# Hybrid decoder block on eight cores: the attention step moved ahead of own-bank waits and reordered, low queries on 128 rows, weighed x in pairs

## The edit

In `side`, the score of step k is issued ahead of the turn of step k-2. The list of steps begins one unit sooner, in V 7, and ends with X 0. For own blocks the call of `side`, and with it the attention step, stands ahead of the waits for the block's bank and inputs. The low queries are multiplied with all 128 rows of the stacked keys, where 64 rows were used. The copy of the four value banks is shared: banks 0 and 2 on VectorE, 1 and 3 on ScalarE. The splits of keys 2 and 3 go from V 7 and mb2 0 to mb2 1 and mb2 4. Units X, I and pb are reordered, and `weigh_x` runs for both halves of an X unit in a row.

```diff
--- before.py
+++ after.py
@@ -97,12 +97,11 @@
             rest = rest[between[q]:]
     assert not rest
     stream += [(b, q) for b in AFTER_ROUNDS for q in range(8)]
-    for d in range(DT):
-        if d % 2 == 0:
-            stream.append(("X", d // 2))
-        stream.append(("I", d))
-        if d < 12:
-            stream.append((FILLERS[d // 4], d % 4))
+    for e in range(DT // 2):
+        stream += [("X", e), ("I", 2 * e)]
+        if e < 6:
+            stream += [(FILLERS[e // 2], 2 * (e % 2)), (FILLERS[e // 2], 2 * (e % 2) + 1)]
+        stream.append(("I", 2 * e + 1))
     order = FILLERS[3:] + LATE + [f"o{j}" for j in range(4)]
     for j in range(FB):
         order += [f"g{j}", f"u{j}"]
@@ -150,11 +149,11 @@
 STEPS = 2 * PAIRS
 
 STEP_AT = {place: n for n, place in enumerate(
-    [("mb1", 6), ("mb1", 7)] + [(b, q) for b in AFTER_ROUNDS for q in range(8)] + [("X", 0), ("X", 0, 1)])}
+    [("V", 7), ("mb1", 6), ("mb1", 7)] + [(b, q) for b in AFTER_ROUNDS for q in range(8)] + [("X", 0)])}
 
 PARTS = ["cmp0", "cmp1", "q"]
 
-SPLIT_AT = {("V", 4): "k0", ("V", 5): "q", ("V", 6): "k1", ("V", 7): "k2", ("mb2", 0): "k3"}
+SPLIT_AT = {("V", 4): "k0", ("V", 5): "q", ("V", 6): "k1", ("mb2", 1): "k2", ("mb2", 4): "k3"}
 
 DECAYED_AT, SIGMOID_AT = ("mb2", 2), ("I", 1)
 PARTS_AT = [("mb2", 4), ("mb2", 5), ("mb2", 6), ("mb2", 7)]
@@ -355,8 +354,8 @@
             "own_f_ready", "ln_done", "px_ready", "dec_done", "qk_ready", "lev_done", "att_taken", "eb_ready", "qe_ready"))
         krot_done, k_ready, kh_ready, ks_ready = sem("krot_done"), sem("k_ready"), sem("keys_hi_ready"), sem("keys_parts_ready")
         cs_done, cmax_ready, cexp_done, pc_ready = (sem(n) for n in ("cs_done", "cmax_ready", "cexp_done", "pc_ready"))
-        s_done, max_ready, exp_done, p_ready, v_done_first, v_done, o_ready, v_ready = (sem(n) for n in (
-            "s_done", "max_ready", "exp_done", "p_ready", "v_done_first", "v_done", "o_ready", "v_ready"))
+        s_done, max_ready, exp_done, p_ready, v_done_first, v_done, o_ready = (sem(n) for n in (
+            "s_done", "max_ready", "exp_done", "p_ready", "v_done_first", "v_done", "o_ready"))
         ostd_ready, ot_ready, ot_turned, oa_ready, sm_ready = (
             sem(n) for n in ("ostd_ready", "ot_ready", "ot_turned", "oa_ready", "merge_gates_ready"))
         late_out, late_turned, late_taken, m_ready = (sem(n) for n in (
@@ -541,7 +540,6 @@
             def score(k):
                 hp, b = k // 2, k % 2
                 kv = hp // 2
-                hi_rows = slice(DH * b, DH * b + DH)
 
                 pe_.wait_ge(parts_lo, PARTS.index("q") + 1)
                 pe_.wait_ge(ks_ready, kv + 1)
@@ -553,7 +551,7 @@
                 mm(ps[:, 6, :], identb[:], maskb[:], True, False)
 
                 mm(ps[:, 6, :], flat(QH[hp // 4][:, 2 * (hp % 4):2 * (hp % 4) + 2, :]), KS[b][kv][:], False, False)
-                mm(ps[:, 6, :], flat(QL[hi_rows, 2 * hp:2 * hp + 2, :]), KS[b][kv][hi_rows, :], False, True).then_inc(s_done, 1)
+                mm(ps[:, 6, :], flat(QL[:, 2 * hp:2 * hp + 2, :]), KS[b][kv][:], False, True).then_inc(s_done, 1)
 
             def turn_probs(k):
                 turn_slot()
@@ -570,7 +568,7 @@
 
                 pe_.wait_ge(turn_taken, prob_turn_no[k])
                 if k == 0:
-                    pe_.wait_ge(v_ready, 1)
+                    pe_.wait_ge(pre_taken, 20)
                 if b == 0:
 
                     pe_.wait_ge(o_ready, hp)
@@ -744,11 +742,11 @@
                 if k is not None:
                     if 0 <= k - VALUE_LAG < STEPS:
                         weigh_values(k - VALUE_LAG)
+                    if k < STEPS:
+                        score(k)
                     if 0 <= k - TURN_LAG < STEPS:
                         turn_probs(k - TURN_LAG)
                         prob_turn_no[k - TURN_LAG] = turns[0]
-                    if k < STEPS:
-                        score(k)
                 if here == (*DECAYED_AT, 0):
                     past()
                 if here == ("pa0", 0, 0):
@@ -895,7 +893,6 @@
 
             def own_whole(u, name, q, tokens, bank, last_q):
 
-                side(name, q, 0)
                 pe_.wait_ge(landed[slot_of[u]], 16 * use_of[u])
                 for j in range(2):
                     done = mm(ps[OWN * j:OWN * (j + 1), bank, :], tokens[:, 2 * q + j, :],
@@ -928,6 +925,7 @@
                     all_tokens(u, name, q)
                 elif name in OWN_BLOCKS:
                     n = OWN_BLOCKS.index(name)
+                    side(name, q, 0)
                     if name == "qa0":
                         pe_.wait_ge(xo_ready, q + 1)
                     if q == 0:
@@ -936,34 +934,28 @@
                         if name == "pb0" and q == 0:
                             pe_.wait_ge(o_ready, PAIRS)
                         own_whole(u, name, q, OBF, OWN_BANK[name], 3)
-                        d = 4 * FILLERS.index(name) + q
-                        if d < 12:
-                            weigh_x(d + 2)
                     else:
                         own_whole(u, name, q, XO, 4, 7)
                 elif name == "X":
-                    if q == 0:
-                        side(name, 0, 0)
-                        weigh_x(0)
-                        side(name, 0, 1)
-                        weigh_x(1)
+                    side(name, q, 0)
+                    weigh_x(2 * q)
+                    weigh_x(2 * q + 1)
                 elif name == "I":
                     side(name, q, 0)
                     project(u, q)
-                    if q >= 12 and q + 2 < DT:
-                        weigh_x(q + 2)
                 elif name in ("w1k", "w1v"):
                     hidden_cmp(u, ("w1k", "w1v").index(name), q)
                 elif name in LATE:
                     n = LATE.index(name)
+                    side(name, q, 0)
                     if name == "pa0" and q == 0:
-                        side(name, 0, 0)
                         pe_.wait_ge(oa_ready, 1)
                     if q == 0 and n >= 2:
                         pe_.wait_ge(late_out, n - 1)
-                    own_whole(u, "first" if (name, q) == ("pa0", 0) else name, q, OAF, n % 2, 3)
+                    own_whole(u, name, q, OAF, n % 2, 3)
                 elif name[0] == "o":
                     j = int(name[1])
+                    side(name, q, 0)
                     if j == 0 and q == 0:
                         pe_.wait_ge(turn_taken, turns[0])
                         pe_.wait_ge(own_taken, len(OWN_BLOCKS))
@@ -974,8 +966,7 @@
                     own_whole(u, name, q, MS, 4 + j % 2, 7)
                 elif name[0] in "gu":
                     j = int(name[1:])
-                    if name == "g0" and q == 0:
-                        side(name, 0, 0)
+                    side(name, q, 0)
                     if j == 0 and name[0] == "g" and q % 2 == 0:
                         pe_.wait_ge(hg_ready, q // 2 + 1)
                     if q == 0:
@@ -987,12 +978,10 @@
                         else:
                             pe_.wait_ge(gate_out if name[0] == "g" else up_out, j - 1)
                     bank = 4 * (j % 2) + (name[0] == "u")
-                    if (name, q) == ("g0", 0):
-                        own_whole(u, "first", q, XF, bank, 7)
-                    else:
-                        own_whole(u, name, q, XF, bank, 7)
+                    own_whole(u, name, q, XF, bank, 7)
                 else:
                     j = int(name[1])
+                    side(name, q, 0)
                     if q == 0:
                         if j == 0:
                             pe_.wait_ge(gate_out, FB)
@@ -1250,6 +1239,11 @@
                             take_probs(k - TURN_LAG)
                         if k < STEPS:
                             exponentiate(k)
+                if here == ("V", 7):
+                    act.wait_ge(bank_done, 3 * ROUND_NAMES.index("V") + 2)
+                    act_fn(Vb[:, 1].rearrange("p a b c -> p (a b c)"), ps[:, 1, :], ACT.Identity, scale=rt[:, 1:2]).then_inc(pre_taken, 1)
+                    act.wait_ge(unit_done, AT["V", 7] + 1)
+                    act_fn(Vb[:, 3].rearrange("p a b c -> p (a b c)"), ps[:, 3, :], ACT.Identity, scale=rt[:, 3:4]).then_inc(pre_taken, 1)
                 if name in OWN_BLOCKS and q == n_units(name) - 1:
                     take_own(name)
                 if here in SPLIT_AT:
@@ -1260,11 +1254,9 @@
                         round_keys(int(what[1]))
                 if here in PARTS_AT:
                     round_att(PARTS_AT.index(here))
-                if here == ("X", 0):
-                    take_weighed(0)
-                    take_weighed(1)
-                if name == "I" and q + 2 < DT:
-                    take_weighed(q + 2)
+                if name == "X":
+                    take_weighed(2 * q)
+                    take_weighed(2 * q + 1)
                 if here == SIGMOID_AT:
 
                     act.drain()
```

(10 more changed lines are left out.)

## What the kernel has to compute

```python
# D_MODEL 2048, SEQ 512, B_HEADS 16, B_KV_HEADS 4, head dim 64, D_FF 5632, float32
def hybrid_mixer(xn, w_in, ...):
    proj = xn @ w_in
    (qa, fa, ia, ga, qb, kc, vc, ks, vs, kw, vw, nsa_g, merge_a, merge_b) = jnp.split(proj, offsets, axis=-1)
    oa = hgrn2_mixer(qa, fa, ia, ga, lb)           # gated linear recurrence, 8 heads
    oa = (rms-normed oa * a_norm_g) * jax.nn.silu(ga)
    ya = oa @ w_proj_a
    ob = nsa_mixer(qb, kc, vc, ks, vs, kw, vw, ...)
    yb = ob @ w_proj_b
    merged = jax.nn.sigmoid(merge_a) * ya + jax.nn.sigmoid(merge_b) * yb
    return merged @ w_out

# nsa_mixer, for each block of queries: three attentions, gated and added
    p_c = masked_softmax(q . k_cmp * scale);  o_cmp = p_c . v_cmp
    p_s = masked_softmax(q . k_selected * scale); o_slc = p_s . v_selected
    p_w = masked_softmax(q . k_window * scale);   o_win = p_w . v_window
    o = gc[..., 0:1] * o_cmp + gc[..., 1:2] * o_slc + gc[..., 2:3] * o_win

def reference(...):
    mix = hybrid_mixer(rms_norm(h, pre_mix_g[l]), ...)
    h = h + rms_norm(mix, post_mix_g[l])
    ff = (jax.nn.silu(h_n @ w_gate) * (h_n @ w_up)) @ w_down
    h = h + rms_norm(ff, post_ffn_g[l])
```

## Where the time went without the edit

| quantity | value |
|---|---|
| time, median of 3 runs | 1014.23 us (992.93 to 1064.47) |
| time of the profiled execution | 994.15 us |
| span of its slowest core | 992.3 us |
| spans of the eight cores | 981.7 to 992.3 us |
| PE busy | 875.1 us, 88% |
| DVE busy | 242.3 us, 24% |
| ACT busy | 206.7 us, 21% |
| chain that ended last | PE 59%, DMA 36%, DVE 2%, ACT 1%, issue 1% |
| HBM over the span | 278 GB/s |

### One profiled run, no edit

One profiled execution on the slowest core, in us unless ns is written; L12 is line 12 of the kernel. 1 busy time (PEld: TensorE's weight loads), 2 busy tenths in 40 slices (PEclk: granted clock), 3 DMA queues, 4 the chain that ended last, 5 costly groups with the idle time before them and its releaser, 6 DMA issues.

```text
span 992.3 us, 11325 instructions; the slowest of 8 cores (981.7 to 992.3 us)
## 1 busy us (share of the span) xinstructions
PE 875.1 (88%) x4467; PEld 446.6 (45%) x4475; DVE 242.3 (24%) x418; ACT 206.7 (21%) x336; POOL 28.7 (3%) x29
## 2 busy tenths in 40 slices
PE   9999999999999989899999999877777777666765
PEld 7666865656566755466654343222221112111110
DVE  5756334224454533520111020000000000000001
ACT  4533431221322223534221230000000001000000
POOL 5400000000000000000000000000000000000000
PEclk9999999999999998999999989999999999999998
DMA  8966566778775569659979999999999999999995
GB/s 277 321 195 211 188 221 243 287 256 291 262 246 172 170 219 317 229 172 315 333 214 319 320 337 318 336 323 332 326 330 325 328 318 335 321 335 315 328 327 169
DMA packets 76836, 277.36 MB, mean 280 GB/s; under 512 B 8800, under 2 KB 8848, under 8 KB 76720
## 3 DMA queue, kind: packets, MB, share of 16 engines
q1 hardware_dynamic: 76064, 274.38, 83.6%
q0 software_dynamic: 720, 2.26, 0.9%
HBM read 275.03 MB, written 0.52 MB: 278 GB/s over the span
## 4 chain that ended last, share of the span: by engine, by line
PE 59%; DMA 36%; DVE 2%; ACT 1%; issue 1%; SPq 0%; DVEq 0%; ACTq 0%
PE ps L513 57%; DMA w_raw<-in_w 36%; PE ps L562 1%; DVE w_lo L1371 0%; DVE negmax L1496 0%; ACT w_hi L1024 0%; DVE values L1636 0%; DVE probs L1506 0%; DVEq L1366 0%; DVE y L1779 0%; SPq L435 0%; ACT probs L1093 0%; ACT own_out L1060 0%; ACT junk L1168 0%; SPq L446 0%
## 5 line engine op out<-in xcount | busy, mean ns | idle before, releaser
L513 PE MATMUL ps<-w_raw,h_gained 128*64 128x512 f32 x704 | 182.7, 622 | 52.4 <-DMA w_raw<-in_w 51.8
L513 PE MATMUL ps<-w_raw,hidden 128*64 128x512 f32 x352 | 97.0, 626 | 43.0 <-DMA w_raw<-in_w 42.0
L513 PEld LDWEIGHTS ps<-w_raw,h_gained 128*64 128x64 f32 x704 | 40.2, 137 | 176.1 <-DMA w_raw<-in_w 123.4
L1371 DVE TENSOR_TENSOR w_lo<-w_raw,w_hi 128x1024 fp32r<-128x1024 f32 x55 | 72.1, 1313 | 178.8 <-ACT w_hi L1024 178.6
L513 PE MATMUL ps<-w_raw,own_x 128*64 128x512 f32 x448 | 109.6, 613 | 0.0
L513 PE MATMUL ps<-x_hi,w_hi 128*128 128x512 f32 x256 | 103.6, 408 | 1.2 <-DVE w_lo L1371 0.7
L513 PE MATMUL ps<-x_lo,w_hi 128*128 128x512 f32 x256 | 99.1, 391 | 0.0
L513 PE MATMUL ps<-x_hi,w_lo 128*128 128x512 f32 x256 | 98.9, 390 | 0.0
L1024 ACT ACTIVATE w_hi<-w_raw 128x1024 fp32r<-128x1024 f32 x55 | 58.2, 1058 | 139.3 <-DMA w_raw<-in_w 113.4
L513 PEld LDWEIGHTS ps<-w_raw,hidden 128*64 128x64 f32 x352 | 18.7, 136 | 118.7 <-DMA w_raw<-in_w 96.8
L513 PEld LDWEIGHTS ps<-x_hi,w_hi 128*128 128x128 f32 x256 | 48.0, 188 | 28.4 <-issue 15.1
(11 more groups left out here) (288 smaller groups left out, 862.1 us busy)
## 6 DMA issues: line engine op xcount, KB each, us to landing
w_raw<-in_w SPq DMA_DIRECT2D x503, 512.0 KB, 18.6
w_raw<-in_x_tok SPq DMA_DIRECT2D x8, 512.0 KB, 12.1
x_in<-in_x_t SPq DMA_DIRECT2D x7, 512.0 KB, 12.3
x_in<-in_x_t SPq DMA_DIRECT2D x2, 256.0 KB, 5.4
w_raw<-in_w SPq DMA_DIRECT2D x2, 256.0 KB, 5.7
cmp_in_k<-cmp_in_k POOLq DMA_DIRECT2D x2, 256.0 KB, 4.7
cmp_in_v<-cmp_in_v POOLq DMA_DIRECT2D x2, 256.0 KB, 6.1
rope_k<-in_rope_k POOLq DMA_DIRECT2D x1, 512.0 KB, 6.2
```

Source lines behind the costliest of these rows:

```text
L513: return nc.tensor.matmul(o, l, r, start=start, stop=stop, skip_group_check=True)
L1371: tt(low[r][:], raw[r][:], whi[p][:].bitcast(F32), SUB).then_inc(lo_ready, 1)
```

## Expected

TensorE was taken to set the pace from 362 to 433 us, the weight stream from 510 us on; waits 6, clock 2.5, low queries 1.5 and pairs 1 sum to 11 of 994 us; forecast 984 us, range 974 to 1005.

## Timing with the edit

The edit saved 1.2% of the run time.

| quantity | before | after |
|---|---|---|
| time, median | 1004.82 us (992.93 to 1064.47, 4 runs) | 982.4 us (981.95 to 985.32, 4 runs) |
| ratio, after to before | | 0.9883, 95% interval 0.9859 to 0.9908 |
| time of the profiled execution | 994.15 us | 982.24 us |
| spans of the cores | 981.7 to 992.3 us | 973.5 to 980.5 us |
| span, mean of eight cores | 988.15 us | 976.38 us |

The ratio leaves out disturbed executions, which is why it is nearer to 1 than the two medians are. The change makes the kernel 1.2% faster; the forecast was 984 us and 1.1%.

The account below looks back on a forecast made before the run.

Parts of the forecast that it names:

- The time saved reaches the end: Attention steps, 362 to 433 us: time saved there should reach the end, as the DMA has idle room to catch up.
- Waits: TensorE's idle time from 362 to 433 us: 6 of 7.9 us would go, by score order, earlier first step and own-bank waits.
- The step that failed: Attention steps: score ahead of turn gives VectorE a whole score more to deliver weighed probabilities, whose waits were 3.1 us.
- Clock: Behind the first-exponential gap, 370 to 380 us, granted clock 0.54: about 4 us over two steps, of which 2.5 counted.
- Low queries: Scores of the attention steps: 128 rows may shorten 0.44 us to the next matmul by 0.1 in 16 steps, 1.5 us.
- Pairs: Weighed x in pairs: estimated to save 0.1 us of switching in each of 8 pairs, counted as 1 us.
- The feared side: First score in V 7 or pairs: TensorE waits anew for ScalarE, clock falls; 8 us lost against 5 gained, 997 us.

## Afterwards

### Why the time and the direction came out as forecast, and the terms did not

**Main cause.** TensorE's products follow each other faster in the changed kernel, and it waits a little less. The stretch from the transposes of the compressed probabilities (V 6) to those of the recurrence's output (pa0) became 10.5 us shorter on the mean of eight cores, 165.25 to 154.73 us, and time of TensorE saved there arrives at the end in full. 8.8 of the 10.5 us are busy time of TensorE (157.30 to 148.52) and 1.7 are idle time (7.95 to 6.21). The largest part is the low queries on 128 rows: with 64 rows, the weights were loaded only as the product ahead ran out, and putting the 64 rows back alone cost 3.6 us.

On cores whose clock stayed at 1.00 the stretch went from 163.9 to 154.3 us, and those 9.6 us divide cleanly: 3.5 are busy time in the attention steps (72.4 to 68.9), 2.7 idle time there (8.9 to 6.2), and 3.4 busy time in the stage behind them, where x is weighed (82.6 to 79.2). The clock is worth another 1.0 on the mean of eight cores.

With the parts put back one at a time, the mean stretch grew by 3.6 us for the low queries on 64 rows, 2.7 for the late first step, 2.4 for x not in pairs, 2.2 for the turn ahead of the score and 0.1 for the waits ahead of the step. The sum, 10.9 us, is near the 10.5, but in part by luck, since the clock fell on a different number of cores in each run. On cores at 1.00 the five give 4.0, 2.3, 2.6, 2.5 and 0.5, together 11.8 where 9.6 were gained. The low queries and the order of score and turn overlap. The two products of the 16 scores took 15.0 us in the kernel before and 11.8 in the changed one with the turn put first again, so 128 rows save 3.2 us in that order (the transposes take 7.9 in both); with the score first they save 5.3, in the products and in the transposes behind them. No two parts were put back together.

**The time saved reaches the end: right, and shown.** The forecast argued that weights bound the kernel from 510 us on (DMA share 0.99), and that before that the DMA waits for buffers that TensorE frees. With 10.98 us of idle products added to the changed kernel's TensorE at the head of this weighing stage, the kernel took 985.71 us and the kernel before 985.59 (ratio 1.0014, 0.9988 to 1.0039). The time behind the stretch stayed at 463.69 us, beside 463.63 on the same chip without them. TensorE's own waits agree on the bound but not on its place: on the changed kernel's slowest core it never waits for weights from 500 to 615 us, where it is busy nearly throughout (102.24 of the last 105 us), and from 615 us on it does for 89.3 us in all:

```profile
PE ps L512 <- DMA w_raw<-in_w: 89.3, 170, 1.5
```

Between before and after the spans shrank by 11.8 us, 10.5 of them in the stretch and 1.6 behind it, less 0.3 by which the stretch began later; what made those 1.6 us is open.

**Waits, forecast 6 of 7.9 us: too large, 1.7 came on the mean, 2.7 on cores at 1.00.** The step that failed is that one order of score and turn removes waits. The two orders wait for different things. With the turn first, TensorE waits for VectorE's weighed probabilities, 5.8 us when this alone was put back; with the score first, it waits for ScalarE's exponential, since the next score needs the bank that the exponential reads, 4.2 us. Score first wins by 1.8 us of idle time, not by all of it. Calling the step ahead of the own-bank waits gave 0.1 us on the mean and 0.5 on cores at 1.00. With this put back, 1.9 us of waits for own_out appeared, and those for the exponential and for the copy of ob shrank by 2.0. And the shorter products gave 1.4 us back as idle time: with 64 rows TensorE idled 4.8 us, with 128 rows 6.2.

**Clock, forecast 2.5 us: nearer 1.** Before, six of eight cores had a granted clock below 1.00 behind the 2 us gap ahead of the second score (0.54 from 370 to 380 us on the slowest core, near the lower of the two levels, 1.2 and 2.4 GHz). They took 165.70 us on the mean over the stretch, the two others 163.48 and 164.34; that is 1.8 us on six of eight cores, 1.35 on the mean. The changed kernel has a fall of its own, on two cores, behind gaps of 1.6 and 1.4 us for the exponential and for ob that all its cores have; it cost 1.57 us on each, 0.4 on the mean. The forecast read the slowest core alone, where the clock had fallen as far as on any, and left out that slower products also use up idle time: the two cores at 1.00 idled 8.44 and 9.36 us, the six others 7.06 to 8.36. With the late start alone put back, the gap (2.06 us) came back and the clock fell on five cores, but to 0.91 from 365 to 385 us, where it was 0.74 to 0.83 before. These five took 1.4 us more than the other three, 0.9 on the mean. What made the clock lower there in the kernel before was not tested.

**Low queries, forecast 1.5 us: 5.3 of busy time, 3.6 net.** The direction was right, the size was a guess at less than a third of the busy time. The 64-row product did not only cost its own distance to the next product, 0.43 against 0.24 us on the mean of 16 steps. It also held up the product ahead of it (0.51 against 0.42 us until the low one starts) and the four transposes behind it (0.59 against 0.54), together 0.33 us in each of 16 steps. In all 16 scores on core 0, the weights of the 64-row operand started to load 0.51 us into the 128-row product ahead, in its last 0.07 us, and the weights behind them again in the last 0.07 us of the 64-row product. With 128 rows the low product's weights started 0.19 us into the product ahead, and those of the transposes, where they come next, right at the start of the low product. Against the kernel before, the gain is less than 5.3: the scores' products went from 15.0 to 10.5 us, but the transposes, which now stand behind the low product, from 7.9 to 8.6.

The Trainium skill, TensorE: Matmul & The Clock Gate, section LDWEIGHTS (loading the stationary operand), says that a weight load takes as long with 32 rows as with 128. The trace agrees for the load itself: 0.18 us with 64 rows, 0.19 with 128. The Trainium skill, same page, section The mechanism, says that weight loads overlap running products only when the row groups (strips of 32 rows of the array) differ; it also says that a load into a background weight buffer can be pulled ahead. The load with all 128 rows overlapped the 128-row product ahead of it, on the same strips, which goes against the first sentence and would fit the second; the load with 64 rows, on strips that this product used too, did not overlap it. The measurement decides.

**Pairs, forecast 1 us: 2.6 in the weighing.** This stage went from 81.77 to 79.20 us by the pairs, with TensorE busy throughout. A pair takes 9.31 us (444.74 to 454.05 on core 0), two halves took 9.70 (twice 458.90 to 463.75), 0.39 less: 0.22 of it in the products with att_hi and att_lo (5.70 against 5.92), 0.20 in those of pb (1.72 against 1.92), none in the projection. The forecast counted 0.1 us for the whole pair. Another 0.8 us of this stage (80.02 to 79.20) came from the last attention step, whose values are now weighed ahead of it; the forecast had no term for this.

**The feared side.** The forecast's way to a slower kernel, a new wait of TensorE for ScalarE behind the first score or in the pairs, did not come true in the weighing (no idle time) and came in part in the steps (4.2 us for the exponential, a clock fall on two cores), at less than what the rest gave.

The total was met by luck, since the errors of the terms cancelled. The forecast took 11 us off 994, which is 983, and said 984; 10.5 were measured in the stretch. It counted 8.5 us for waits and clock, and 3.7 came (2.7 and 1.0). It counted 2.5 for the products, and 6.9 came: 3.5 in the steps, 3.4 in the weighing.

### What to carry to other kernels

On an engine that is busy 90% of a stretch, look at the distance from one product to the next before counting its waits: it shows what a small operand or a change of kind costs. Here a quarter of such time came back as another wait, and of the 6 us of idle time that were to go, more than half stayed. Where two waits alternate in a loop, reordering trades one for the other, so price the wait that the new order makes before taking the old one off. Whether saved time reaches the end is quickly settled by adding idle work of the same length at the same place.

### What the runs showed of the hardware

A product with 64 of 128 rows between 128-row products cost about 0.33 us more than the same product with all rows, though its weight load is as short (0.18 against 0.19 us) and it multiplies half as much. Its weights and those of the next product start to load only in the last 0.07 us of the product ahead, where the weights of the same product with all rows start 0.19 us into it. Filling up the rows was worth 3.6 us over 16 such products here.

After a 2 us gap of TensorE the granted clock fell on six of eight cores in one kernel (0.74 to 0.83 from 365 to 385 us) and on five in another (0.91), and not on the others, which ran the same code; after gaps of 1.6 and 1.4 us it fell on two of eight. The cores on which it fell took from about 1 to 3 us longer over the stretch than the others.
